# Hybrid decoder layer, first FFN: hi and lo columns of the activation added in one PSUM range by three matmuls

### What does this kernel compute?

```python
def swiglu(h, w_gate, w_up, w_down):
    return (jax.nn.silu(h @ w_gate) * (h @ w_up)) @ w_down
...
h = rms_norm(x, ffn1_norm[i])                                   # x: 512 x 1024
x = x + 0.5 * swiglu(h, ffn1_w_gate[i], ffn1_w_up[i], ffn1_w_down[i])   # D_FF = 2816
```

### What was edited?

The 384-column matmul of a block becomes two of 192 columns with the same hi weights, and all three matmuls of a block write the same 192 PSUM columns. The lo half of the banks is no longer written. ACT's copy of it and DVE's sum are gone; DVE scales straight from PSUM, and `gu_scaled` now tells PE that the banks are free. In the residual after the FFN one of two DVE additions per tile is gone. The buffer `part_lo` stays allocated under another name.

```diff
-                act.wait_ge(w_used, C_GU1 + 2 * f + 2)
-                nc.scalar.activation(part_lo[:, b], psum[:, 2 * b:2 * b + 2, TOK:2 * TOK], ACT.Copy).then_inc(gu_copied, 1)
                 round_to(ahead(f) if f else 6)
...
-                dve.wait_ge(gu_copied, f + 1)
-                link(nc.vector.tensor_tensor(gate_up[:, b], psum[:, 2 * b:2 * b + 2, 0:TOK], part_lo[:, b], ALU.add))
-                nc.vector.nop().then_inc(gu_taken, 1)
                 if f == 0:
                     lo_to(6)
                     dve.wait_ge(rstd1_ready, 1)
-                nc.vector.tensor_tensor(gate_up[:, b], gate_up[:, b], rstd1[:].unsqueeze(1).broadcast_to([P, 2, TOK]),
-                                        ALU.mult).then_inc(gu_scaled, 1)
+                dve.wait_ge(w_used, C_GU1 + 2 * f + 2)
+                nc.vector.tensor_tensor(gate_up[:, b], psum[:, 2 * b:2 * b + 2, 0:TOK],
+                                        rstd1[:].unsqueeze(1).broadcast_to([P, 2, TOK]), ALU.mult).then_inc(gu_scaled, 1)
...
-                link(nc.vector.scalar_tensor_tensor(x_t[:, d, :], b[:, TOK:2 * TOK], 0.5, x_t[:, d, :], ALU.mult, ALU.add))
                 nc.vector.scalar_tensor_tensor(x_t[:, d, :], b[:, 0:TOK], 0.5, x_t[:, d, :], ALU.mult, ALU.add)\
                     .then_inc(x1_ready, 1)
...
                 w = parts(c, col, P)
                 if part != 1:
-                    ins = nc.tensor.matmul(dst[:, 0:2 * TOK], w[0], x.rearrange("p a t -> p (a t)"), start=first, stop=False)
+                    nc.tensor.matmul(dst[:, 0:TOK], w[0], x[:, 0, :], start=first, stop=False)
+                    ins = nc.tensor.matmul(dst[:, 0:TOK], w[0], x[:, 1, :], start=False, stop=False)
                 if part != 0:
                     ins = nc.tensor.matmul(dst[:, 0:TOK], w[1], x[:, 0, :], start=False, stop=last)
...
-                    pe.wait_ge(gu_taken, f - 1)
+                    pe.wait_ge(gu_scaled, f - 1)
...
-                    pe.wait_ge(gu_taken, NF)
+                    pe.wait_ge(gu_scaled, NF)
```

More of the change, by code:

```diff
@@ L169, in layer @@
                 late_lo.append(sb(f"lo{i}", [P, CHUNK], F32R, stack=view))
-        part_lo = sb("part_lo", [P, 2, 2, TOK])
+        sb("spare", [P, 2, 2, TOK])
         gate_up = sb("gate_up", [P, 2, 2, TOK])
@@ L222, in layer @@
         sq_summed, stat1_done, rstd1_ready = sem("sq_summed"), sem("stat1_done"), sem("rstd1_ready")
-        gu_copied, gu_taken, gu_scaled, silu_done, act_made, act_hi, act_ready = (
-            sem("gu_copied"), sem("gu_taken"), sem("gu_scaled"), sem("silu_done"), sem("act_made"), sem("act_hi"),
-            sem("act_ready"))
+        gu_scaled, silu_done, act_made, act_hi, act_ready = (
+            sem("gu_scaled"), sem("silu_done"), sem("act_made"), sem("act_hi"), sem("act_ready"))
         down_part, x1_ready, hm_hi, hm_ready, x1_squared, acc_ready = (
```

### Where does the old version spend its time?

How to read it: one execution, slowest core, us unless ns; L and a number is a source line. 1 busy time by engine, 2 the same in 40 slices (tenths; PEclk the granted TensorE clock), 3 DMA queues, 4 the chain that set the end, 5 groups by cost and what they waited for, 6 DMA issues and landing times.

```text
span 306.4 us, 4246 instructions; the slowest of 8 cores (298.1 to 306.4 us)
## 1 busy us (share of the span) xinstructions
PE 279.6 (91%) x1642; PEld 215.1 (70%) x1642; DVE 185.0 (60%) x265; ACT 155.8 (51%) x263; POOL 31.6 (10%) x27
## 2 busy tenths in 40 slices
PE   5499999999999999999999997689999999997681
PEld 5299999999999999999999986545433334321120
DVE  1886999999889888655574875764522333010114
ACT  4638776776766667654553874731353224110132
POOL 3800000000000000000000388320000000000000
PEclk9579999999999999999999998857999999999997
DMA  6999999999999998877788799921899999999981
GB/s 157 312 350 334 339 337 306 320 338 336 328 335 318 343 305 234 245 229 213 216 224 244 216 310 321 324 73 23 244 304 323 347 344 351 320 303 330 348 331 34
DMA packets 24595, 85.86 MB, mean 280 GB/s; under 512 B 2880, under 2 KB 3520, under 8 KB 24576
## 3 DMA queue, kind: packets, MB, share of 16 engines
q1 hardware_dynamic: 24576, 85.59, 86.9%
HBM read 85.32 MB, written 0.26 MB: 279 GB/s over the span
## 4 chain that ended last, share of the span: by engine, by line
PE 77%; DMA 14%; DVE 6%; ACT 1%; SPq 1%; issue 0%
PE bank L850 34%; PE bank L852 16%; PE bank L990 14%; DMA raw<-in_weights 12%; DVE h L627 2%; DMA x_t<-in_x 2%; PE bank L871 2%; PE bank L865 2%; PE bank L866 2%; PE bank L867 2%; DVE s L734 1%; DVE q_f L698 1%; PE bank L969 1%; PE bank L859 1%; DVE pool_g L723 1%; PE bank L1037 1%
## 5 line engine op out<-in xcount | busy, mean ns | idle before, releaser
L850 PE MATMUL bank<-h,hi 128*128 128x384 f32 x352 | 104.4, 370 | 6.6 <-DVE h L627 4.5
L621 DVE TENSOR_TENSOR lo<-raw,hi 128x1024 fp32r<-128x1024 f32 x76 | 91.9, 1227 | 18.6 <-ACT hi L413 18.6
L413 ACT ACTIVATE hi<-raw 128x1024 fp32r<-128x1024 f32 x83 | 85.9, 1050 | 12.9 <-PE bank L852 10.1
L852 PE MATMUL bank<-h,lo 128*128 128x192 f32 x352 | 88.6, 256 | 0.0
L850 PEld LDWEIGHTS bank<-h,hi 128*128 128x128 f32 x352 | 66.8, 190 | 8.5 <-issue 3.1
L852 PEld LDWEIGHTS bank<-h,lo 128*128 128x128 f32 x352 | 68.0, 195 | 0.0
L850 PE MATMUL bank<-act,hi 128*128 128x384 f32 x176 | 51.1, 364 | 0.0
L990 PE MATMUL bank<-raw,h_f 128*64 128x512 f32 (+1 forms) x224 | 47.7, 568 | 2.0 <-DMA raw<-in_weights 1.7
L852 PE MATMUL bank<-act,lo 128*128 128x192 f32 x176 | 44.3, 252 | 0.0
L990 PEld LDWEIGHTS bank<-raw,h_f 128*64 128x64 f32 x224 | 14.9, 136 | 29.9 <-issue 24.6
L852 PEld LDWEIGHTS bank<-act,lo 128*128 128x128 f32 x176 | 33.6, 191 | 0.0
(11 more groups left out here) (139 smaller groups left out, 255.0 us busy)
## 6 DMA issues: line engine op xcount, KB each, us to landing
raw<-in_weights SPq DMA_DIRECT2D x159, 512.0 KB, 14.6
x_t<-in_x SPq DMA_DIRECT2D x2, 384.0 KB, 5.4
raw<-in_weights SPq DMA_DIRECT2D x2, 256.0 KB, 5.2
pool_w<-in_pool_w SPq DMA_DIRECT2D x1, 256.0 KB, 15.3
bands<-in_bands SPq DMA_DIRECT2D x1, 128.0 KB, 15.5
out<-x_nat SPq DMA_DIRECT2D x1, 128.0 KB, 2.3
out<-x_nat SPq DMA_DIRECT2D x2, 64.0 KB, 1.9
mask<-in_mask SPq DMA_DIRECT2D x1, 96.0 KB, 16.2
```

The costliest lines, as they stand in the source:

```text
L413: nc.scalar.activation(hi_slot(c)[:], raw[SLOT[c]][:], ACT.Copy).then_inc(w_hi_act, 1)
L621: nc.vector.tensor_tensor(lo[slot][:], raw[slot][:], f32(hi_slot(c)[:]), ALU.subtract)\
L850: ins = nc.tensor.matmul(dst[:, 0:2 * TOK], w[0], x.rearrange("p a t -> p (a t)"), start=first, stop=False)
L852: ins = nc.tensor.matmul(dst[:, 0:TOK], w[1], x[:, 0, :], start=False, stop=last)
```

### How fast was the old version?

| what | value |
|---|---|
| time, median of 3 runs | 310.05 us (309.65 to 311.59) |
| time of the profiled execution | 308.37 us |
| its span, on the slowest core | 306.4 us (cores: 298.1 to 306.4) |
| PE busy, matmuls | 279.6 us (91%), 1642 |
| PE weight loads | 1642 |
| DVE busy | 185.0 us (60%) |
| ACT busy | 155.8 us (51%) |
| copy of the lo half, ACT line 443 | 22 times, 485 ns each |
| sum of the halves, DVE line 641 | 22 times, 556 ns each |
| scaling, DVE line 646 | 22 times, 558 ns each |
| chain of waits, by engine | PE 77%, DMA 14%, DVE 6% |

### What did the forecast say?

TensorE was taken to bound the first FFN; 34 to 49 ns more a block, over 528 blocks, added 18 to 26 us to the kernel before, with nothing counted for ACT and DVE: 331 us, likely between 313 and 340 us.

### Did it help?

The kernel now needs 7.9% more time.

| | before | after |
|---|---|---|
| time, median | 310.13 us (309.65 to 311.59, 4 runs) | 335.18 us (4 runs: 334.32, 334.32, 336.04, 369.38) |
| ratio, 95% interval | | 1.079 (1.071 to 1.087) |
| span of the profiled execution | 306.4 us | 332.5 us |
| PE busy; matmuls, and as many loads | 279.6 us, 1642 | 306.9 us, 2170 |
| DVE busy, ACT busy | 185.0, 155.8 us | 167.1, 148.7 us |

The run at 369.38 us had one die at a lower clock, so the ratio leaves it out; without it the median after the change is 334.32 us. The change made the kernel 8% slower: 24.2 us (310.13 to 334.32 us). DVE and ACT have 18 and 7 us less to do, and the time still grew.

A forecast was written before the change was run, and what follows sets the result against it.

The forecast's parts named there:

- TensorE is the limit, and what ACT and DVE are spared is worth nothing: First FFN, 40 to 70 us: TensorE always busy, 287 ns a block; 22 ACT copies and 22 DVE sums removed count nothing.
- The size: First FFN: three 192-column matmuls a block cost 34 to 49 ns more than the pair, 18 to 26 us over 528 blocks.
- The upper price: Eight 192-column matmuls in a row at half clock, 207 ns each: at full clock 336 ns a block, 49 more, 26 us.
- The lower one: From the mixer's 256-column matmuls: at least 107 ns per 192-column matmul, 321 ns a block, 34 more, 18 us.
- The mechanism: First FFN: 528 added matmuls with 528 weight loads lie on the path, for the same number of columns.
- The other side: First FFN: 0.09 us spacing holds for all three matmuls, 270 ns a block, 9 us off, about 301 us; chance 0.11.
- The ring is no cushion: At 130 to 150 us, DMA share 0.77, weight loads already wait for PE, so the end moves with the FFN.

### Why was the prediction right, and where its steps were off?

The main cause: the change turns a block of two matmuls into one of three, each with a load of 128 weight columns, and 192 columns, which pass in 0.09 us, are too few to hide such a load of 0.111 us. Each of the three then steps by 0.111 us, and a block takes 0.332 us in place of 0.287 us; 45 ns for 528 blocks on the critical path are 23.8 us of the 24.2 us by which the time grew (310.13 to 334.32 us). With the three matmuls as in the change, but only half the weight columns loaded in two of them, the block was back at 0.287 us and the kernel took 311.83 us, beside 310.71 us for the kernel before on the same chip.

- **TensorE is the limit, and what ACT and DVE are spared is worth nothing.** Right. With the copy and the sums left out, but the 384-column matmul kept, the time was that of the kernel before, 311.66 against 311.62 us, ratio 1.000 (0.997 to 1.003).
- **The size.** The prediction priced a 192-column matmul among its like from two sides: at least 107 ns, from the 256-column matmuls of the mixer, and 1.17 times a pair, from eight in a row at half the clock. That gave 18 to 26 us more, and 331 us as the likeliest time, between the two; it took 334.32 to 336.04 us. The upper price was near, 49 ns a block forecast and 45 measured: three matmuls took 1.16 times a pair at the full clock. It was read from matmuls that each wait for a load of their own, so it held the load without naming it. The lower one, 34 ns, was the term that was too small: it was a bound from the price of a column, 107 ns for a 192-column matmul, which took 111 ns; nearly 4 ns, three times, are the 11 ns missing. Narrowing two of the three matmuls to 64 columns changed nothing in a block at the same half clock (0.64 us), so columns do not set the price; the load does.
- **The mechanism.** The prediction said only that the matmuls with their loads lie on the path; it did not say that the load sets their step. The runs showed it: the split alone, into separate PSUM columns, took 334.7 us, so the repeated adding shows no cost, and a load added to the kernel before without a column more cost 0.21 us a block at half the clock.
- **The other side.** The way to be faster was that the 0.09 us seen after a 192-column matmul holds for all three. It does not hold with full loads, where all three steps were 0.11 us. With loads of 64 weight columns in two of the matmuls, two of three steps were 0.09 us. In the kernel before, the step before it was 0.20 us, and only the sum of the two could be carried over. A single step between two recorded starts is no price.
- **The ring is no cushion.** Right. The DMA share at 130 to 150 us fell from 0.77 to 0.61, and the wait for the last weights began 24.1 us later.

The remaining 0.4 us lies within the interval of the ratio (1.071 to 1.087) and was not traced to a cause.

The Trainium skill, page "TensorE: Matmul & The Clock Gate", section "LDWEIGHTS (loading the stationary operand)", says that the time of a weight load goes by its columns, in nanoseconds the columns divided by 1.2, and not by the rows. By that, an estimate from the page, 128 columns take 107 ns and 64 take 53 ns. The traces agree at the full clock: the step with full loads is 0.111 us, and a load of 64 columns no longer sets the step, which is 0.09 us there. At half the clock they differ: the loads of 128 columns started every 0.213 us, and the measurement decides.

### What carries over to other kernels?

Where weights are stationary, price a matmul as the longer of its columns and the next weight load, and count the loads: one 384-column matmul hid its neighbour's load, and two of 192 on the same weights paid for one more. Don't split a matmul below the length of a load to spare engines that nobody waits for; first take the relief alone, which here measured zero. Take the price of a new sequence from a stretch that repeats that very sequence, here eight 192-column matmuls in a row, and scale it by a stretch of the old sequence at the same clock.

### What did the runs show of the hardware?

- A PE that is never idle can stay at half its clock. With 64 columns in two of three matmuls, PE was busy 150.00 of the 150 us from 40 to 190 us, and the granted clock was 0.50 from 10 us to 350 us (496.15 us). So it was with half the weight columns there too (407.51 us), and with the lo matmul of the kernel before cut in two (552.1 us), although in the last as many columns passed per block as before. Waits at the start don't tell these kernels from the others: from 8 to 30 us PE waited 7.4 us for DVE and ACT with 64 columns and 7.9 us with the lo matmul cut in two, but also 6.7 us in the kernel after, where the clock rose near 20 us, and 8.1 us with all 192 columns and half the weight columns, where it rose near 23.5 us. What decides is not shown.
- The step that a load of 128 weight columns sets follows the clock: 0.213 us at half, 0.111 us at the full one.
- The recorded clock can be wrong for a core. With 64 columns in two of three matmuls, core 0 shows 1.00 from 100 to 130 us, with 143 matmuls there, exactly as many as core 1, which shows 0.50. The count of matmuls in a stretch is the check.
